# Mixture-of-experts layer: expert weights in a ring of 23 matrices instead of 7 experts, overflow branch moved ahead of the main pass

**Trace summary.** One profiled execution on the slowest core, in us unless ns is written; L12 is line 12 of the kernel. 1 busy time (PEld: TensorE's weight loads), 2 busy tenths in 40 slices (PEclk: granted clock), 3 DMA queues, 4 the chain that ended last, 5 costly groups with the idle time before them and its releaser, 6 DMA issues.

```text
span 613.3 us, 7932 instructions
## 1 busy us (share of the span) xinstructions
PE 511.7 (83%) x3060; PEld 341.6 (56%) x3060; DVE 266.6 (43%) x434; ACT 159.2 (26%) x312; POOL 150.5 (25%) x129
## 2 busy tenths in 40 slices
PE   4999999999999977998528996788888887878692
PEld 4887776677667745886425553455444444544340
DVE  3300187779566645006522763332333231336167
ACT  4221445454544533225200111111111010111132
POOL 3433445535131310440010231111111111121000
PEclk9999999999999977999757998998888898999897
DMA  6433223932112133589940149999999999999743
GB/s 243 135 103 97 75 69 131 262 101 69 34 36 69 45 137 128 201 302 405 386 168 26 39 132 418 416 415 418 417 415 417 416 415 416 417 417 418 290 161 137
DMA packets 53239, 144.12 MB, mean 235 GB/s; under 512 B 11014, under 2 KB 27414, under 8 KB 45008
## 3 DMA queue, kind: packets, MB, share of 16 engines
q1 hardware_dynamic: 48160, 134.40, 57.0%
q0 software_dynamic: 5040, 9.18, 4.4%
HBM read 135.45 MB, written 16.27 MB: 247 GB/s over the span
## 4 chain that ended last, share of the span: by engine, by line
PE 39%; issue 8%; DMA 7%; DVE 6%; ACT 1%; SPq 0%; DVEq 0%; POOLq 0%
PE bank L1400 17%; PE bank L1427 8%; DMA gate_w<-in_w_gate 6%; PE bank L1388 2%; PE bank L1196 2%; PE bank L1198 2%; PE bank L1197 2%; PE bank L1402 2%; DMA xe<-h_rows,idx_all 1%; PE bank L1344 1%; PE bank L1413 1%; DVE hx L1158 1%; DVE xeT L1010 0%; DVE xeT L1014 0%; DVE hx L867 0%
## 5 line engine op out<-in xcount | busy, mean ns | idle before, releaser
L1400 PE MATMUL bank<-gate_w,xeT 128*64 128x256 f32 x512 | 133.1, 419 | 44.9 <-issue 42.1
L1402 PE MATMUL bank<-up_w,xeT 128*64 128x256 f32 x512 | 133.6, 420 | 0.0
L1400 PEld LDWEIGHTS bank<-gate_w,xeT 128*64 128x64 f32 x512 | 75.0, 152 | 82.4 <-issue 56.7
L478 POOL TENSOR_TENSOR w_lo<-raw,w_hi 128x1024 fp32r<-128x1024 f32 x32 | 80.6, 2520 | 131.4 <-ACT w_hi L586 131.4
L1402 PEld LDWEIGHTS bank<-up_w,xeT 128*64 128x64 f32 x512 | 74.9, 152 | 0.0
L1023 DVE TENSOR_TENSOR silu_hid<-silu_hid,bank 64x256 f32<-64x256 f32 x32 | 13.5, 423 | 136.4 <-ACT silu_hid L709 136.4
L1427 PE MATMUL bank<-down_w,hidT 128*64 128x512 f32 x256 | 61.4, 599 | 1.8 <-issue 1.8
L709 ACT ACTIVATE silu_hid<-bank 64x256 f32<-64x256 f32 x32 | 12.0, 376 | 186.1 <-PE bank L1402 186.1
L1196 PE MATMUL bank<-xT_hi,w_hi 128*128 128x512 f32 x128 | 53.6, 418 | 0.8 <-ACT values L605 0.8
L1198 PE MATMUL bank<-xT_lo,w_hi 128*128 128x512 f32 x128 | 50.7, 396 | 0.0
L1197 PE MATMUL bank<-xT_hi,w_lo 128*128 128x512 f32 x128 | 50.5, 395 | 0.0
(11 more groups left out here) (165 smaller groups left out, 795.4 us busy)
## 6 DMA issues: line engine op xcount, KB each, us to landing
gate_w<-in_w_gate SPq DMA_DIRECT2D x32, 1024.0 KB, 24.9
up_w<-in_w_up SPq DMA_DIRECT2D x32, 1024.0 KB, 24.6
down_w<-in_w_down SPq DMA_DIRECT2D x32, 1024.0 KB, 24.1
raw<-in_w_in SPq DMA_DIRECT2D x24, 512.0 KB, 3.9
expert_rows<-xe SPq DMA_DIRECT2D x1, 4096.0 KB, 15.1
raw<-in_w_out SPq DMA_DIRECT2D x8, 512.0 KB, 3.4
hx<-in_x SPq DMA_DIRECT2D x4, 512.0 KB, 5.2
h_rows<-hx SPq DMA_DIRECT2D x4, 512.0 KB, 11.4
```

Of the source, the lines that this page charges most:

```text
L478: nc.gpsimd.tensor_tensor(w_lo[:, slot, :], raw[:, slot, :], w_hi[:, slot, :].bitcast(F32), ALU.subtract).then_inc(s_lo, 1)
L1400: nc.tensor.matmul(GATE[h], xeT[:, m % 2, c, half(h)], gate_w[r][:, c, :], start=(c == 0), stop=(c == KD - 1))
L1402: mm = nc.tensor.matmul(UP[h], xeT[:, m % 2, c, half(h)], up_w[r][:, c, :], start=(c == 0), stop=(c == KD - 1))
```

**Starting point.**

| | us |
|---|---|
| median of 3 runs | 609.51 |
| lowest, highest | 609.0, 616.18 |
| profiled execution, first to last instruction | 613.3 |
| PE busy | 511.7 |
| DVE busy | 266.6 |
| ACT busy | 159.2 |
| POOL busy | 150.5 |

**Reference program.**

```python
x = layer_norm(ALPHA * x + hybrid_mixer(x), ln1_g, ln1_b)
# hierarchical_moe: top 1 of 4 groups, then top 2 of the 8 experts in it
hid = silu(einsum('bsd,edf->bsef', x, w_gate[g])) * einsum('bsd,edf->bsef', x, w_up[g])
y   = y + einsum('bsef,efd->bsd', hid * cw[..., None], w_down[g])
x = layer_norm(ALPHA * x + moe(x), ln2_g, ln2_b)
```

**Change tried.** The ring becomes one of 23 single matrices (18 of them, n = 0 to 17, loaded before the branch). Matrices are numbered in the order of PE's use: gate 0, up 0, gate 1, up 1, down 0, gate 2, up 2, down 1 and so on; the last four are gate 31, up 31, down 30, down 31. Matrix n waits for the use of matrix n - 23. Ring slot 22 lies over gain and shift: its first load (n = 22, up of expert 7) is issued after n = 28, behind the wait on s_scaled.

```diff
-    RING = 7
+    RING = 23
...
-        arena = (top[0] + 63) // 64 * 64
-        top[0] = arena
+        MATRIX = KD * F * 4
+        assert FB * D * 4 == MATRIX
+        fail = sb("fail", [P, 2, 2, S + 1])
...
+        gain = sb("gain", [P, D])
+        shift = sb("shift", [P, D])
+        tables_off = top[0]
+        ids_at = sb("ids_at", [P, 2 * T, 2, E])
+        empty = sb("empty", [P, 2, MOE_PAIRS])
+        idx_x = sb("idx_x", [P, 2, MOE_PAIRS], I32)
         idx_get = sb("idx_get", [P, 1], I32)
         idx_put = sb("idx_put", [P, 1], I32)
-        empty = sb("empty", [P, 2, MOE_PAIRS])
-        xe_off = attention_end
+        rank_x = sb("rank_x", [P, 2, T])
+        assert top[0] <= tables_off + MATRIX
+        HOMES = [*range(20), 22, 21, 20]
+        assert len(HOMES) == RING
+        ring_in, ring_down = [], []
+        for r in range(RING):
+            o = arena + HOMES[r] * MATRIX
...
+        MATRICES = 3 * E
+        def turn_of(e, which):
+            if which == DOWN_W:
+                return MATRICES - 1 if e == E - 1 else 3 * e + 4
+            return which if e == 0 else 3 * e - 1 + which
+        def matrix_at(n):
+            if n < 2 or n == MATRICES - 1:
+                return (0, n) if n < 2 else (E - 1, DOWN_W)
+            return ((n - 4) // 3, DOWN_W) if n % 3 == 1 else ((n + 1) // 3, (n + 1) % 3)
...
+            def matrix(n):
+                e, which = matrix_at(n)
+                r = n % RING
+                if n >= RING:
+                    e0, which0 = matrix_at(n - RING)
+                    if which0 == DOWN_W:
+                        sp.wait_ge(s_dn, e0 + 1)
+                    else:
+                        sp.wait_ge(s_gu, e0 + 1)
+                if which == DOWN_W:
+                    sp.dma_start(ring_down[r][:, :, :], w_down_v[:, e:e + 1, :, :].rearrange("p e b d -> p (e b) d")
+                                 ).then_inc(s_ring[r], 16)
                 else:
-                    sp.dma_start(down_w[r][:, :, :],
-                                 w_down_v[:, one, :, :].rearrange("p e b d -> p (e b) d")).then_inc(s_down_w[r], 16)
...
             sp.wait_ge(s_pq, PAIRS)
-            expert_weights(0, 0)
+            sp.wait_ge(s_tr, FIRST_SOFT)
+            for n in range(5):
+                matrix(n)
             sp.wait_ge(s_pv, ALL)
-            for n in range(FIRST_OUT + 4, CHUNKS):
-                out_chunk(n)
-                m = n - FIRST_OUT - 1
-                expert_matrix(m // 3, m // 3, m % 3)
-            for m in range(KD - 1, 3 * 4):
-                expert_matrix(m // 3, m // 3, m % 3)
+            for c in range(4, KD):
+                out_chunk(FIRST_OUT + c)
+                matrix(c + 1)
+            for n in range(9, 12):
+                matrix(n)
             sp.wait_ge(s_mix, T)
-            expert_weights(4, 4)
+            matrix(12)
+            matrix(13)
             for t in range(T):
                 sp.wait_ge(s_h, t + 1)
                 sp.dma_start(h_v[:, t, :], hx[:, t, :]).then_inc(s_hst, 16)
-            expert_weights(5, 5)
-            sp.wait_ge(s_sq, T)
-            sp.wait_ge(s_idx, 1)
-            expert_matrix(6, 6, 0)
-            expert_matrix(6, 6, 1)
-            sp.wait_ge(s_scaled, T)
-            expert_matrix(6, 6, 2)
-            for e in range(RING, E):
-                sp.wait_ge(s_gu, e - RING + 1)
-                expert_matrix(e % RING, e, 0)
-                expert_matrix(e % RING, e, 1)
-                sp.wait_ge(s_dn, e - RING + 1)
-                expert_matrix(e % RING, e, 2)
-            sp.wait_ge(s_dn, E - 4)
-            sp.dma_start(gain2[:, :], everywhere(ln2_g[0], D)).then_inc(s_vec2, 16)
-            sp.dma_start(shift2[:, :], everywhere(ln2_b[0], D)).then_inc(s_vec2, 16)
+            for n in range(14, X_GATE):
+                matrix(n)
             sp.wait_ge(s_passes, 1)
...
-            sp.wait_ge(s_all, 1)
+            sp.wait_ge(s_clear, 1)
+            sp.wait_ge(s_get, 16)
+            LATE, AFTER = RING - 1, 29
+            for n in range(X_GATE, LATE):
+                matrix(n)
+            for n in range(RING, MATRICES):
+                if n == AFTER:
+                    sp.wait_ge(s_scaled, T)
+                    matrix(LATE)
+                matrix(n)
+            sp.wait_ge(s_dn, E - 6)
+            sp.dma_start(gain2[:, :], everywhere(ln2_g[0], D)).then_inc(s_vec2, 16)
+            sp.dma_start(shift2[:, :], everywhere(ln2_b[0], D)).then_inc(s_vec2, 16)
+            sp.wait_ge(s_gu, E - 4)
+            for h in range(2):
+                sp.wait_ge(s_put[h], 16 * LAST)
             for t in range(T):
                 sp.dma_start(first_y[:, t, :], y_v[:, 0, t, :]).then_inc(s_first[t], 16)
...
-            pool.wait_ge(s_odd, 1)
-            for e in range(2 * LAST):
-                if e % 2 == 1 and (e + 5) // 2 < MOE_PAIRS:
-                    get((e + 5) // 2)
-                put(e)
-            for h in range(2):
-                pool.wait_ge(s_put[h], 16 * LAST)
             pool.wait_ge(s_passes, 1)
             n_passes = pool.value_load(passes_i[0:1, 0:1], min_val=0, max_val=S // SLOTS)
             with pool.If(n_passes > 1):
                 with pool.Fori(1, n_passes) as ps:
                     pool.sem_inc(x_go, 1)
...
                         pool.nop(nofuse=True)
             with pool.Else():
                 pool.nop(nofuse=True)
-            pool.sem_inc(s_all, 1)
+            pool.sem_inc(s_clear, 1)
+            get(1)
+            get(2)
+            pool.wait_ge(s_odd, 1)
+            for e in range(2 * LAST):
+                if e % 2 == 1 and (e + 5) // 2 < MOE_PAIRS:
+                    get((e + 5) // 2)
+                put(e)
...
         def _(act):
             nc.scalar.preload_act_table_set("sigmoid_and_others")
+            act.wait_ge(s_line_out, 16)
+            act.dma_start(turned[:, :, :], bass.AP(line_dram.tensor, 0, [[1, P], [LINE, HEADS_CA], [1, NEAR]])
+                          ).then_inc(s_bias, 16)
...
-                if e >= 2 * LAST:
-                    act.wait_ge(s_all, 1)
-                elif e >= 2:
+                if e == 0:
+                    act.wait_ge(s_clear, 1)
+                if e >= 2:
                     act.wait_ge(s_put[h], 16 * (e // 2))
...
+            def turned_tokens(m):
+                act.wait_ge(s_xeT, m + 1)
+                if m >= 2:
+                    act.wait_ge(s_gu, 2 * m - 2)
+                for c in range(KD // 2, KD):
+                    ins = nc.scalar.activation(xeT[:, m % 2, c, :], XE[:, c, :], ACT.Identity, bias=shift_T[:, c:c + 1],
+                                               scale=gain_T[:, c:c + 1])
+                ins.then_inc(s_xeTa, 1)
...
+            turned_tokens(0)
+            turned_tokens(1)
+            silu(0)
+            for e in range(E):
+                if e + 1 < E:
+                    silu(e + 1)
+                if e % 2 == 1 and (e + 3) // 2 < MOE_PAIRS:
+                    turned_tokens((e + 3) // 2)
                 first_half_out(e)
             centre_and_root(T)
...
-                                        gain_T[:, :].unsqueeze(2).broadcast_to([P, KD, 2 * SLOTS]),
+                low = slice(0, KD // 2)
+                nc.vector.tensor_tensor(xeT[:, m % 2, low, :], XE[:, low, :],
+                                        gain_T[:, low].unsqueeze(2).broadcast_to([P, KD // 2, 2 * SLOTS]),
                                         ALU.mult).then_inc(s_xg, 1)
                 dve.wait_ge(s_xg, m + 1)
-                nc.vector.tensor_tensor(xeT[:, m % 2, :, :], xeT[:, m % 2, :, :],
-                                        shift_T[:, :].unsqueeze(2).broadcast_to([P, KD, 2 * SLOTS]), ALU.add
+                nc.vector.tensor_tensor(xeT[:, m % 2, low, :], xeT[:, m % 2, low, :],
+                                        shift_T[:, low].unsqueeze(2).broadcast_to([P, KD // 2, 2 * SLOTS]), ALU.add
                                         ).then_inc(s_xeTs, 1)
...
             with dve.Else():
                 dve.nop(nofuse=True)
-            for e in range(2 * LAST, E):
-                product(e)
-                turned_out(e)
+            scaled_rows(0)
+            turned_tokens(0)
+            scaled_rows(1)
+            turned_tokens(1)
+            product(0)
+            turned_out(0)
+            scaled_rows(2)
+            for e in range(E):
+                if e + 1 < E:
+                    product(e + 1)
+                if e % 2 == 1 and (e + 3) // 2 < MOE_PAIRS:
+                    turned_tokens((e + 3) // 2)
                 second_half_out(e)
+                if e + 1 < E:
+                    turned_out(e + 1)
+                if e == 0:
+                    scaled_rows(3)
+                if e == E - 5:
+                    last_places()
+                if e == E - 4:
+                    dve.wait_ge(s_turned, 1)
+                    nc.vector.tensor_copy(place_T[:, :, :].rearrange("p t n -> p (t n)"), bank[:, 6, :]
```

(33 more changed lines are left out.)

203 lines of the change are left out of this document (70 added, 133 removed).

**Outcome.** Faster: a run takes 5.5% less time than it did.

The changed kernel takes 576.12 us (median of 5 runs, 574.35 to 584.11) where the kernel before takes 609.27 (median of 5, 608.09 to 616.18): ratio 0.945, 95% interval 0.942 to 0.948. The forecast was 570, range 561 to 588, so the time lies in the range, 6 us above the forecast.

What follows compares the result with a forecast made beforehand. It took weight traffic to bound the expert stage's second half, its first wasted by SP's 52.9 us wait for scaled rows. 613.3 + 2.4 - 36.3 - 5.7 = 573.7, 39.6 less; 609.5 - 39.6 = 570 us, range 561 to 588.

Steps and rivals of the forecast that it cites:

- T: Landing of the last weight matrix: 576.1 us before, forecast at 539.8 without the start shift, 36.3 earlier.
- Start, +2.4: Kernel start: ACT waits for the bias line before its first work, adding 2.4 us (2.1 to 2.8), nothing absorbing it.
- Gather 0, 3.3 us on an idle DMA: Before the expert pass: the first gather lands about 3.3 us after issue, at about 312.9 in place of 317.0.
- PE's branch, costed at 4.8 us: Ahead of the expert pass: PE branches for 4.8 us beside the first gather, not wholly hidden, and is free at 315.0.
- Loads, 222.3 us from the landing of n = 18 to T: Expert pass: 77 matrices at 2.77 us take 213.3 us, plus 4 for gathers and scatters and 5 for gaps.
- gaps (5) and gathers (4): Expert loads: 5 us (0 to 10) of early dry DMA, and up to 4 us for added gathers and scatters.
- gathers meet full traffic from the first pair: Expert pass, part of the rival that PE sets the pace or starts late: 580 to 590 us, chance 0.12.
- ACT's table: Between pair 1's xeT and silu(0): a table switch costs 1.3 us or 0; taken as 0, 1.3 kept in range.
- The end: Closing stage: the sum begins at T + 9.7 in place of T + 15.4, 5.7 us less; 21.8 us behind it stay.
- From span to median: Whole kernel: the difference of 39.6 us on the profiled execution, 3.8 above the median, is taken off 609.5, giving 570.
- PE did not set the pace: Expert pass, rival: PE sets the pace or starts late, the pass ending some 20 us later; 580 to 590 us, chance 0.12.
- The rate was not lowered: Expert loads, rival: with PE and DMA both full, traffic runs at 380 in place of 408 GB/s; 586 us, chance 0.07.

Runs made afterwards that it cites:

- e1: The changed kernel run again, with no edit: 574.95 us, ratio 0.943 to the kernel before.
- e9: The kernel before with 32 bytes left free behind fail, so operands begin at multiples of 64 bytes: 610.98 us, ratio 1.001.
- e2: The kernel before with all four scaled rows made ahead of pair 0's xeT; ring, order and branch unchanged: 584.43 us, ratio 0.956.
- e8: The changed kernel with ACT issuing the turned read of the bias line behind its first operations on xT: 573.47 us, ratio 0.941.
- e7: The changed kernel with the ring in the order gate, up, down of each expert, PE's order kept: 578.58 us, ratio 0.953.
- e6: The changed kernel with the overflow branch and its second pass left out on every engine: 574.43 us, ratio 0.941.
- e3: The changed kernel with pair 1's gather into its own buffer, issued behind pair 0's, ahead of branch and loads: 572.66 us, ratio 0.943.
- e4: The changed kernel with the silu's table set loaded once, ahead of ACT's first turned tokens: 575.68 us.

**Why the forecast was right, and where its numbers were off.**

The marks of the profiles in us, with the step from the mark before in brackets. The forecast column is the prediction's own sum with its 2.4 us of start; for the first residual it is 279.55 + 2.4.

| | before (profiled) | forecast | e1 | e9 (old order) |
|---|---|---|---|---|
| first residual | 279.6 | 282.0 | 276.2 | 277.0 |
| gather 0 issued | 309.5 (30.0) | 311.9 (30.0) | 306.2 (30.0) | 307.0 (30.0) |
| first product | 321.9 (12.3) | 320.9 (9.0) | 315.7 (9.5) | 319.3 (12.3) |
| T | 576.2 (254.3) | 542.2 (221.3) | 542.2 (226.5) | 573.5 (254.2) |
| closing sum | 591.6 (15.4) | 551.9 (9.7) | 551.5 (9.3) | 584.1 (10.6) |
| end | 613.3 (21.7) | 573.7 (21.8) | 573.2 (21.7) | 605.8 (21.7) |

**The mechanism** was right: the gain sits in the step to T, since SP's one wait for the scaled rows is gone (e2). Moving scaled_rows alone is enough for most of it, 26.8 of 30.6 us from first residual to T; the rest of that stretch is shared by the ring of single matrices, the new order and the branch's place, which were not taken apart there.

**The sum against the span** came out within 0.5 us (573.7 and 573.2), but that is luck: the first residual came 5.8 us earlier than forecast, the way from there to T took 5.8 longer, and the two cancel.

**Start, +2.4.** The term was about right (1.9 measured, e8 against e7). What was missed is the faster attention stage, 3 to 5 us at the first residual, of which up to 2 can be chance: the diff moves fail, and with it the operands behind it, and the prediction gave that no term. It only costed "the one element less in the rows of fail" at nothing. e9 shows 1.3 us for the place of the operands.

**Gather 0, 3.3 us on an idle DMA.** It took 5.7 (e1) although the last load ahead of it had landed; the price from the earlier trace rows did not carry over, 2.4 us. That price was of the second gather, which again took 3.3 in the old order of e9, and the second gather is smaller: the queue of POOL's transfers moved 0.20 MB for it in before, with 95 of its 144 packets under 512 bytes, and 0.30 MB for gather 0 in e1, with 72 of 144 (packets, MB, share of the 16 engines):

```profile
q0 software_dynamic: 144, 0.20, 21.1%
```

```profile
q0 software_dynamic: 144, 0.30, 20.6%
```

Without the branch the same gather 0 took 4.2 (e6). So about 0.9 us may go with its size, and 1.5 with the branch; in e1 three packets of the instruction queues fall into the gather, in e6 none. That these three make it longer wasn't tried, nor was the smaller descriptor scratch. The prediction's "at most 0.2 MB" for a transfer was too low for the same reason. PE's branch, costed at 4.8 us, took 0.36, so that the first product was only 0.5 us later than predicted behind its gather's issue.

**Loads, 222.3 us from the landing of n = 18 to T.** It was 225.4 (316.8 to 542.2), 3.1 more. The first six intervals, up to n = 25, took 22.8 us, 6.2 more than six times 2.77, and the other 71 took 202.6, 5.9 more than 71 times 2.77: 12.1 where gaps (5) and gathers (4) had been given 9. The dry stretch was foreseen ("when the DMA has been dry since about 331"): 0 GB/s from 331.7 to 334.8. Its cause was only half foreseen. PE did not finish gate_up(1) late because it was slow, but because gather 1 lay behind four loads (9.4 us) and the silu of expert 0 behind ACT's half of pair 1; the prediction had "gathers meet full traffic from the first pair" as a rival and left it out of the sum. From the first product to the end of gate_up(1) it had 14.5 us; e1 has 19.0, and e3, with gather 1 early, 15.6. The full rate once PE and DMA are both busy, the point it called the weakest, held: 415 GB/s.

**ACT's table.** Taken as 0, kept at 1.3; the 0 was the author's choice between the two, as no row shows where the load would stand. In e1 two loads of 1.28 us stand there, at 307.46 ahead of the first xeT and at 326.85 between pair 1's xeT and silu(0), so the second was in the place feared; removing it alone gave nothing (e4). The second stands between its neighbours with no gap beside it (326.82 to 328.14). The first (ACT L749) stands behind the branch and ahead of the new activations; in e6, without the branch, no load stands ahead of them, and only the one ahead of the silu is left (1.28 us at 327.59). Why the first goes with the branch is not shown.

**The end.** SP issued the reads of first_y 0.5 us ahead of T, when the last scatter had landed (forecast 1.5). Closing sum at T + 9.3 (9.7), end at T + 31.1 (31.5). But -5.7 as a gain was wrong: 15.4 was that of an execution whose PE branch took 4.8 us and whose clock fell behind it. In e9, with 1.5 us and no fall, it is 10.6, and the new order saves 1.3 of that.

**From span to median.** "The profiled execution is 3.8 above the median of the runs; I take the difference over" is the step that failed, and with it most of the 6 us. A time is 1.8 us longer than its span (575.06 and 573.2 in e1), so the profiled execution of before, at 613.3, was 5.6 above the median, and 4.8 of that lay behind T, in the branch and what follows it (37.1 us from T to the end, 32.3 in e9), which the change removes. The gain was counted on the long execution and its excess taken off once more. Read as a span, the sum gives 573.7 + 1.8 = 575.5 us, which is within 1 us of both 576.12 and 574.95. The times differ by 33.1 us, the spans of e9 and e1 by 32.6, and not by 39.6.

**Rivals.** PE did not set the pace: it was busy in 115 of 115 us beside a full DMA (415 GB/s, e1), had caught up by 455 us, and from there waited for loads. The rate was not lowered. POOL's three transfers of a pair, 6 to 9 us each, did not wait for one another with the scratch of 2048: pairs follow each other in 12.4 us. The profile puts its waits down to ACT, DVE and PE, but for two of 3.6 and 9.2 us in the expert pass of e1, for which it names nothing. No run set the scratch to another size by itself, so at what size it would hold POOL back, if at any, is not shown.

One slip ahead of the prediction: the late load n = 22, which lies over gain and shift, is down of expert 6; up of expert 7 is n = 21. It changes no number.

**What to carry to other kernels.**

When one queue issues all loads, look at the first wait in it that is not for a buffer: everything behind pays for it (52.9 us of wait here), and moving the work it waits for may give most of what a new buffer scheme does (26.8 of 30.6 us, e2). When the gain is taken from one profiled execution, ask for each term that the change removes whether it has its usual length there, before the surplus of that execution over the median is carried over. Gathers that the first work waits for go ahead of the loads that they would queue behind (gather 1 took 9.4 us behind four of them in e1, 5.0 ahead of them in e3).

**What the runs showed of the hardware.**

- PE's branch took 4.8, 5.4 and 1.5 us at the end of the old pass (before, e2, e9) and 0.36 to 0.37 in all eight profiles with it in front. The three long ones end 1.4 us behind a 16 KB packet of the instruction queue (q8); what sets the length was not tried.
- A gather into 128 rows moved 0.20 to 0.30 MB in the first pairs. On a DMA free of loads the one of 0.20 took 3.3 us (e9) and the one of 0.30 took 4.2 (e6) or, beside three instruction packets, 5.7 (e1). The one of 0.20 took 9.4 behind four 1 MB loads; under full weight traffic gathers took 7.6 to 9.4 (e1).
- PE busy in 115.00 of 115.00 us at clock 1.00 and 415 GB/s of loads went together (e1, 340 to 455 us).
- Products of 128x512 took 233 ns with their two operands at different offsets within 64 bytes (before) and 229 with both at a multiple of 64, at clock 1.00 (e9); 227 in the changed kernel (e1, e8).
- In two profiled executions (the first of the changed kernel and e4) the clock fell to half 10 us behind the first residual in place of 19, and the router took 36 us in place of 29.
